# Two transformer blocks in one kernel: the branch mixing over both PSUM halves, and a sub-layer norm moved into an attention pipeline

## The edit

Mixing: even steps use psG, odd steps psA. TensorE waits for the end of step m-2 instead of m-1. The first step makes both gates before it needs the split branches, and TensorE no longer waits for the other engines' phase end before it. ScalarE splits the next step's first weight block before the logarithm of this step, and VectorE its low part before the minimum. The chunks of `mixed` are split within the last step, all but the last one, and c_o's first product waits for them chunk by chunk.

Norm: head n-1's squares, sum, root, Newton step and gain are made in units 4n+1 to 4n+3 of the attention pipeline (each head has four units), its split in unit 4n+4; only the last head (and the split of the one before) is left behind the last unit. The norm uses N_t, B_r and bank 2 of psA, and writes its low part to B_ql, from which b_o reads.

```diff
-        def product(par, wslot, k0, xh, xl, tok, ks=KC, bank=None, ready=None, free=None):
+        def product(par, wslot, k0, xh, xl, tok, ks=KC, bank=None, ready=None, free=None, ps=psG):
...
-                out = place(par)[:, b, 0:hi - lo] if bank is None else psG[:, bank + b, 0:hi - lo]
+                out = place(par)[:, b, 0:hi - lo] if bank is None else ps[:, bank + b, 0:hi - lo]
...
-        def product_by_chunks(par, wslot, k0, xh, xl, tok, ready=None, free=None):
+        def product_by_chunks(par, wslot, k0, xh, xl, tok, ready=None, free=None, low=n_lo):
...
-                    pe.wait_ge(n_lo, ready + k + 1)
+                    pe.wait_ge(low, ready + k + 1)
...
-        def project(name, tok, r0, xh, xl, between=None):
+        def project(name, tok, r0, xh, xl, between=None, ready=None):
...
-                    product(j, s, j * KC, xh, xl, tok)
+                    if ready is not None and 2 * b + j == 0:
+                        product_by_chunks(0, s, 0, xh, xl, tok, ready=ready, low=x_lo)
+                    else:
+                        product(j, s, j * KC, xh, xl, tok)
...
+            if n >= 3:
+                pe.wait_ge(l_t, n - 2)
...
+        def sub_sums(n):
+
+            pe.wait_ge(b_exp, min(8 * n + 16, 2 * B_UNITS))
+            pe.wait_ge(l_sq, n + 1)
+            pe.matmul(psA[:, 2, :], ones, B_sq[:, 0:SEQ], start=True, stop=True).then_inc(l_ss, 1)
...
                 b_scores(u + 1)
             if qi == 0 and n + 1 < KC:
                 b_sums(n + 1)
+            if qi == 3 and n:
+                sub_sums(n - 1)
             if qi < 2 and n + 1 < KC:
                 b_product(n + 1, 1, qi)
             if qi == 1 and n + 1 < KC:
                 b_sum(u - 1)
         b_sum(B_UNITS - 1)
-        for n in range(KC):
-            pe.wait_ge(l_sq, n + 1)
-            if n >= 4:
-                pe.wait_ge(l_t, n - 3)
-            pe.matmul(psA[:, n % 4, :], ones, B_t[:, n % 2, 0:SEQ], start=True, stop=True).then_inc(l_ss, 1)
+        sub_sums(KC - 1)
         pe.wait_ge(o_lo, 2 * KC)
-        project("b_o", SEQ, 136, O_hi[:, :, META:], O_lo[:, :, META:])
+        project("b_o", SEQ, 136, O_hi[:, :, META:], B_ql)
...
-        over()
-
-
-        def mix(m, first=False):
+
+
+        phases += 1
+        pe.drain().then_inc(s_phase, 1)
+
+
+        def mix(m, ps, wait=True, first=False):
+
+            gate = lambda s: product(0, s, 0, xhi[:, :, META:], xlo[:, :, META:], SEQ, bank=s, ps=ps)
             pe.wait_ge(w_split[0], use("c_mix", m, 0) + 1)
+            if wait:
+                pe.wait_ge(x_end, m - 1)
+            gate(0)
+            if first:
+                pe.wait_ge(w_split[1], use("c_mix", m, 1) + 1)
+                gate(1)
+                pe.wait_ge(x_lo, 12)
+            product(0, 0, KC, X_ah, X_al, SEQ, ks=4, bank=2, ps=ps)
             if not first:
-                pe.wait_ge(x_end, m)
-            product(0, 0, 0, xhi[:, :, META:], xlo[:, :, META:], SEQ, bank=0)
-            product(0, 0, KC, X_ah, X_al, SEQ, ks=4, bank=2)
-            pe.wait_ge(w_split[1], use("c_mix", m, 1) + 1)
-            product(0, 1, 0, xhi[:, :, META:], xlo[:, :, META:], SEQ, bank=1)
-            product(0, 1, KC, X_hh, X_hl, SEQ, bank=3)
-
-        pe.wait_ge(x_lo, 12)
-        mix(0, True)
-        repeat(pe, 1, 8, mix)
-        pe.wait_ge(x_lo, 12 + KC)
+                pe.wait_ge(w_split[1], use("c_mix", m, 1) + 1)
+                gate(1)
+            product(0, 1, KC, X_hh, X_hl, SEQ, bank=3, ps=ps)
+
+        def two_mixes(i):
+            mix(2 * i, psG)
+            mix(2 * i + 1, psA)
+        mix(0, psG, wait=False, first=True)
+        mix(1, psA, wait=False)
+        repeat(pe, 1, 4, two_mixes)
                 mm = pe.transpose(psA[:, b + c // 4, (c % 4) * P:(c % 4 + 1) * P], E_x[:, c, tok], ident)
             mm.then_inc(e_tr, 1)
-        project("c_o", SEQ, 272, xhi[:, :, META:], xlo[:, :, META:], between=route)
+        project("c_o", SEQ, 272, xhi[:, :, META:], xlo[:, :, META:], between=route, ready=12)
...
+        def sub_square(n):
+
+            act.wait_ge(b_o, 4 * n + 4)
+            act.wait_ge(b_ss, min(KC + n + 3, 2 * KC))
+            act.activation(B_sq[:, 0:SEQ], B_o[:, n, 0:SEQ], ACT.Square).then_inc(l_sq, 1)
+
+        def sub_root(n):
+            act.wait_ge(l_ss, n + 1)
+            act.wait_ge(b_t, min(KC + n + 3, 2 * KC))
+            if n:
+                act.wait_ge(l_t, n)
+            own.done(act.activation(B_r[:, 0:SEQ], psA[:, 2, :], ACT.Ln, scale=1.0 / P, bias=EPS))
+            act.activation(B_r[:, 0:SEQ], B_r[:, 0:SEQ], ACT.Exp, scale=-0.5).then_inc(l_root, 1)
+
+        def sub_high(n):
+            act.wait_ge(l_t, n + 1)
+            act.activation(O_hi[:, n, META:], N_t[:, 0:SEQ], ACT.Copy).then_inc(o_hi, 1)
+
         square(KC, 0, T)
         root(KC, inner_banks, T)
         roped_high(KC)
                 roped_high(KC + n + 1)
             if u + 1 < B_UNITS:
                 b_exps(u + 1)
+            if qi == 0 and n >= 2:
+                sub_high(n - 2)
             if qi == 0 and n + 1 < KC:
                 root(KC + n + 1, inner_banks, T)
             b_turned(u)
+            if qi == 1 and n:
+                sub_square(n - 1)
+            if qi == 3 and n:
+                sub_root(n - 1)
             if qi == 2 and n + 3 < KC + 2:
                 b_weights(n + 3)
             if qi == 3 and n + 2 < KC:
                 square(KC + n + 2, n % 2, T)
-        for n in range(KC + 1):
-            if n < KC:
-                if n == 0:
-
-                    act.wait_ge(b_o, 32)
-                else:
-                    act.wait_ge(l_ss, n)
-                if n >= 2:
-                    act.wait_ge(l_ss, n - 1)
-                act.activation(B_t[:, n % 2, 0:SEQ], B_o[:, n, 0:SEQ], ACT.Square).then_inc(l_sq, 1)
-                act.wait_ge(l_ss, n + 1)
-                if n >= 2:
-
-                    act.wait_ge(l_t, n - 1)
-                r = B_raw[:, n % 2, 0:SEQ]
-                own.done(act.activation(r, psA[:, n % 4, :], ACT.Ln, scale=1.0 / P, bias=EPS))
-                act.activation(r, r, ACT.Exp, scale=-0.5).then_inc(l_root, 1)
-            if n >= 1:
-                act.wait_ge(l_t, n)
-                act.activation(O_hi[:, n - 1, META:], B_p[:, (n - 1) % 2, 0, 0:SEQ], ACT.Copy).then_inc(o_hi, 1)
+        sub_high(KC - 2)
+        sub_square(KC - 1)
+        sub_root(KC - 1)
+        sub_high(KC - 1)
...
+        def inner_high(c):
+            act.wait_ge(x_end, c + 1)
+            act.activation(xhi[:, c, META:], X_m[:, c, :], ACT.Copy).then_inc(x_hi, 1)
+
+        def mix(m, ps, first=False, nxt=None):
             own.body(m, 2)
             g = GC + 44 + 4 * m
             b = 0 if nxt else m + 1
-            act.wait_ge(g_done, G0 + g + 3)
-            if not isinstance(m, int) or m:
-
+            if first:
+                act.wait_ge(g_done, G0 + g + 2)
+            else:
+                high(nxt or "c_mix", b, 0, g + 2)
+                act.wait_ge(g_done, G0 + g + 3)
                 act.wait_ge(x_end, m)
-            softplus_log(X_t[:, :, :], psG[:, 0:2, :]).then_inc(x_l, 1)
+            softplus_log(X_t[:, :, :], ps[:, 0:2, :]).then_inc(x_l, 1)
+            if first:
+                high("c_mix", b, 0, g + 3)
+            if nxt:
+                for c in range(2):
+                    inner_high(c)
             act.wait_ge(x_m, m + 1)
             act.activation(X_t[:, :, :], X_t[:, :, :], ACT.Exp).then_inc(x_s, 1)
-            high(nxt or "c_mix", b, 0, g + 2)
+            if nxt:
+                for c in range(2, KC - 1):
+                    inner_high(c)
             high(nxt or "c_mix", b, 1, g + 4)
-        mix(0)
-        repeat(act, 1, 7, mix)
-        mix(7, "c_o")
+
+        def two_mixes(i):
+            mix(2 * i, psG)
+            mix(2 * i + 1, psA)
+        mix(0, psG, first=True)
+        mix(1, psA)
+        repeat(act, 1, 3, two_mixes)
+        mix(6, psG)
+        mix(7, psA, nxt="c_o")
         own.end(8)
-        for c in range(KC):
-            if c == 0:
-                act.wait_ge(x_end, KC)
-            act.activation(xhi[:, c, META:], X_m[:, c, :], ACT.Copy).then_inc(x_hi, 1)
+        inner_high(KC - 1)
...
+        def sub_norm(n):
+
+            dve.wait_ge(l_root, n + 1)
+            if n:
+                dve.wait_ge(o_lo, KC + n)
+            t = N_t[:, 0:SEQ]
+            newton(B_r[:, 0:SEQ], psA[:, 2, :], (t, t), P)
+            dve.scalar_tensor_tensor(out=t, in0=B_o[:, n, 0:SEQ], scalar=gains[:, QG + 2:QG + 3], in1=B_r[:, 0:SEQ],
+                                     op0=ALU.mult, op1=ALU.mult).then_inc(l_t, 1)
+
+        def sub_low(n):
+            dve.wait_ge(o_hi, KC + n + 1)
+            dve.tensor_tensor(B_ql[:, n, :], N_t[:, 0:SEQ], O_hi[:, n, META:].bitcast(F32), ALU.subtract).then_inc(o_lo, 1)
         b_key_read(0)
         b_key_scale(0)
                 b_key_rope(n + 1)
             if qi == 2 and n + 3 < KC + 2:
```

(61 more changed lines are left out.)

## The computation

```python
# block one: each head's output (8 heads, 128 wide) is normed before the output projection
o = rmsnorm(o, b_subln_g[j]) * (1.0 - lam_init)
h = h + merge_heads(o).astype(h.dtype) @ b_w_o[j]
...
# block two: two gates, two projected branches
mixed = jax.nn.sigmoid(gate_a) * y_a + jax.nn.sigmoid(gate_h) * y_h
h = h + mixed @ w_o[layer]
# gate_a, gate_h: u @ w_in (1024 deep); y_a: o_a @ w_attn_out (512 deep); y_h: o_h @ w_hgrn_out (1024 deep)
```

## Baseline

| what | value |
|---|---|
| time, median of 3 runs | 2981.73 us (2981.59 to 2986.43) |
| time of the profiled execution | 2988.53 us |
| its span | 2986.9 us |
| TensorE matmul busy | 2681.5 us (90%) |
| VectorE busy | 1376.7 us (46%) |
| ScalarE busy | 917.3 us (31%) |
| mean granted TensorE clock | 0.929 |
| DMA, mean over the span | 127 GB/s |

### One profiled run, no edit

The page is one execution under the profiler, slowest core; times in us unless marked ns, Lnnn a source line. Parts: engine busy times, 40 slices in busy tenths (PEclk is TensorE's granted clock), DMA queues, the critical chain, the costliest instruction groups (busy, mean ns, idle before and its releaser), DMA issues. The chain is left out here.

```text
span 2986.9 us, 42430 instructions
## 1 busy us (share of the span) xinstructions
PE 2681.5 (90%) x17186; PEld 2116.3 (71%) x17186; DVE 1376.7 (46%) x2227; ACT 917.3 (31%) x1395; POOL 60.7 (2%) x168
## 2 busy tenths in 40 slices
PE   7999989999996997799999798999688879999994
PEld 6888879999975885578887677888566645454441
DVE  4222225555586776555555556888422332121112
ACT  3333333222243444322223344555222311111111
POOL 0101000000000000000000000000000000000001
PEclk9999989999998996899999898999789989999996
DMA  2010112222221010122222110111122359999995
GB/s 106 34 36 28 43 40 86 85 98 87 96 71 39 33 43 29 56 89 104 89 97 72 43 45 29 70 56 53 50 74 77 144 231 423 423 422 423 423 423 197
DMA packets 55972, 378.25 MB, mean 127 GB/s; under 512 B 6448, under 2 KB 6464, under 8 KB 13888
## 3 DMA queue, kind: packets, MB, share of 16 engines
q1 hardware_dynamic: 51552, 361.10, 31.3%
q0 software_dynamic: 4320, 15.73, 1.4%
HBM read 365.80 MB, written 11.01 MB: 126 GB/s over the span
## 5 line engine op out<-in xcount | busy, mean ns | idle before, releaser
L509 PE MATMUL psG<-xhi,whi 128*128 128x264 f32 (+1 forms) x1352 | 465.5, 344 | 54.6 <-DVE wlo L1802 27.1
L510 PE MATMUL psG<-xlo,whi 128*128 128x264 f32 (+1 forms) x1352 | 455.0, 337 | 0.0
L511 PE MATMUL psG<-xhi,wlo 128*128 128x264 f32 (+1 forms) x1352 | 452.7, 335 | 0.0
L1802 DVE TENSOR_TENSOR wlo<-raw,whi 128x2048 fp32r<-128x2048 f32 (+2 forms) x144 | 311.5, 2169 | 82.9 <-ACT whi L1267 82.4
L1267 ACT ACTIVATE whi<-raw 128x2048 fp32r<-128x2048 f32 (+2 forms) x144 | 259.8, 1809 | 264.3 <-PE psG L511 142.3
L509 PEld LDWEIGHTS psG<-xhi,whi 128*128 128x128 f32 x1352 | 269.4, 199 | 96.8 <-DVE wlo L1802 30.2
L510 PEld LDWEIGHTS psG<-xlo,whi 128*128 128x128 f32 x1352 | 269.4, 199 | 22.9 <-issue 1.4
L511 PEld LDWEIGHTS psG<-xhi,wlo 128*128 128x128 f32 x1352 | 268.5, 199 | 22.6
L2593 DVE SCALAR_TENSOR_TENSOR E_s<-psA,E_l 128x512 f32<-128x512 f32 x17 | 11.8, 692 | 371.1 <-ACT E_l L1553 371.1
L1202 PE MATMUL psA<-E_rawF,E_xg 128*64 128x512 f32 x816 | 178.0, 592 | 0.8 <-DVE E_xg L2572 0.8
L1947 DVE TENSOR_TENSOR h<-h,psG 128x512 f32<-128x512 f32 (+1 forms) x152 | 102.2, 691 | 103.2 <-PE psG L511 102.6
(11 more groups left out here) (444 smaller groups left out, 5231.9 us busy)
## 6 DMA issues: line engine op xcount, KB each, us to landing
E_rawF<-in_w_moe SPq DMA_DIRECT2D x102, 1024.0 KB, 21.1
E_rawB<-in_w_moe SPq DMA_DIRECT2D x68, 1024.0 KB, 17.9
raw<-in_w_mlp SPq DMA_DIRECT2D x64, 1024.0 KB, 4.8
E_rawD<-in_w_moe SPq DMA_DIRECT2D x34, 1024.0 KB, 24.5
raw<-in_w_c_h SPq DMA_DIRECT2D x16, 1024.0 KB, 4.9
y_rows<-E_y POOLq DMA_DIRECT2D x17, 512.0 KB, 7.9
raw<-in_w_a_qkv SPq DMA_DIRECT2D x8, 1024.0 KB, 4.9
raw<-in_w_b_kv SPq DMA_DIRECT2D x8, 1024.0 KB, 4.8
```

What stands on the lines that cost most here:

```text
L509: pe.matmul(out, whi[:, wslot, wt], xh[:, k, lo:hi], start=(k == 0), stop=False)
L510: pe.matmul(out, whi[:, wslot, wt], xl[:, k, lo:hi], start=False, stop=False)
L511: mm = pe.matmul(out, wlo[:, wslot, wt], xh[:, k, lo:hi], start=False, stop=(k == ks - 1))
L1802: dve.tensor_tensor(wlo[:, s, 0:tiles * P], raw[:, s, 0:tiles * P], whi[:, s, 0:tiles * P].bitcast(F32), ALU.subtract).then_inc(w_split[s], 1)
```

## Timing with the edit

New time over old: 0.978, so faster.

The changed kernel takes 2919.77 us (median of 4 runs, 2911.72 to 2924.53) against 2982.77 us before: a ratio of 0.978, 95% interval 0.9764 to 0.9795, so it is faster by 2.2%, 63 us. The time lies inside the stated range of 2892 to 2921 us, near its upper end. The profiled execution of the changed kernel, 2911.72 us, is its fastest; the one before, 2988.53 us, is above its median. The two traces are thus 77 us apart, 14 us more than the medians, and about 13 us of that stands in stages that the change does not touch (10.2 us of it ahead of the first output of the attention).

What follows compares the result with a forecast made beforehand. It took TensorE's waits for chains of ScalarE and VectorE to set the end in both stages. Norm 14 us net plus mixing 62 us gave 76 us saved: 2906 us, 2892 to 2921 in 8 of 10 cases.

Steps and rivals of the forecast that it cites:

- The steps of the mixing: Mixing: with weights split early and the other PSUM half, a step takes 19.5 us instead of 25.5, saving 42 us.
- The first step: Mixing: the first step's gates, 48 matmuls of 11 us, fit into TensorE's 13.9 us wait, saving 11 us.
- the end of the stage: End of mixing: six of eight splits done early and seven chunks of c_o's first product run ahead, saving 9 us.
- What the norm saves behind the attention: Behind the attention: the norm loop of 40.2 us shrinks to about 9.5 us for one head, saving 31 us.
- What the norm costs within the attention: Attention pipeline: the norm adds 2.5 us on each of seven heads, 17 us back, leaving net 14 us.
- most fits into VectorE's gaps: Attention pipeline: most of the norm's 4.3 us a head fits VectorE's gaps, as VectorE works 15.9 of 24 us.
- The way to a slower kernel that the forecast named: Norm delays seven heads by 5 us each (35 us), mixing steps take 30 us: about 3000 us; slower had chance 0.02.

## Review

### Why the prediction was right on the whole and wrong on the norm

The main cause of the measured gain is the mixing: with the norm loop put back behind the attention and only the mixing changed, the kernel took 2913.3 us, a ratio of 0.977 (0.974 to 0.980), against 0.978 (0.976 to 0.980) for the whole change. The forecast of 2906 us was 14 us too low, and the miss is in the norm: by the traces the mixing gave 66 us for a forecast of 62, and the norm -1 for a forecast of +14. That the time still lies in the stated range, by 1 us, is in part luck: the mixing gave 4 us that the forecast had left out, and without them it would have been outside.

- **The steps of the mixing, forecast at 19.5 us instead of 25.5, 42 us in all: right.** They took 19.5 us at a granted clock of 1.00, and seven of them became 41.8 us shorter. The forecast rested on the rate of a stage where TensorE never waits (110 matmuls in 25 us), and the stage did reach that rate. It takes both parts of the edit. With the first weight block split late again, the steps took 25.8 us on average and TensorE waited 3.9 us for the weights, as in the kernel before, although the second PSUM half was in use (about 40 us slower than the whole change). With the weights early but one half only, TensorE waited 2.2 us for the sum and a step took 23.1 us on average (26 us slower). The two waits lay one over the other: taking away the shorter one alone gave nothing.
- **The first step, forecast at 11 us, and the end of the stage, forecast at 9 us: right.** The traces give 13.4 and 10.4 us. The gates fit into the old wait of 13.9 us. In the kernel before, the first 11 of their matmuls ran at 0.43 us each instead of 0.23, some 2.3 us more; that part was hidden there too, and the forecast had left it out. The whole mixing gave 66 us by the traces, for a forecast of 62.
- **What the norm saves behind the attention, forecast at 31 us: right.** It fell from 40.2 to 9.5 us, 30.7.
- **What the norm costs within the attention, forecast at 2.5 us a head, 17 us: half of what it was.** This is the mis-sized term. The stretch from the first to the last copy of the attention's outputs took 188.9 us in the kernel before, 185.8 us with only the mixing changed, and 221.0 us with the norm inside: 32 to 35 us, 4.6 to 5.0 us for each of seven heads. So the norm nets -1 to -4 us by the traces, not +14, and nothing that the times can tell: 2913.3 us without the move, 2919.8 with it.

The step that failed was "most fits into VectorE's gaps", drawn from VectorE's 15.9 busy of 24 us. Those gaps were not free time. They were waits within one chain: scores, maxima, exponentials, weights, turning, outputs. What is put between two links of it on VectorE delays the next link. The changed kernel's trace shows the place. VectorE's timeline, then ScalarE's:

```profile
1073.14 0.70 DVE L1905 TENSOR_TENSOR B_raw<-psG,N_r 128x528 f32<-128x528 f32 x1
1075.59 0.69 DVE L1857 TENSOR_SCALAR N_t<-psA 128x512 f32<-128x512 f32 x1 [1.74 <-ACT B_r L1532]
1076.31 0.69 DVE L1858 TENSOR_TENSOR N_t<-N_t,B_r 128x512 f32<-128x512 f32 x1
1077.04 0.69 DVE L1859 TENSOR_TENSOR N_t<-N_t,B_r 128x512 f32<-128x512 f32 x1
1077.77 0.69 DVE L1860 SCALAR_TENSOR_TENSOR B_r<-N_t,B_r 128x512 f32<-128x512 f32 x1
1078.49 0.75 DVE L2176 SCALAR_TENSOR_TENSOR N_t<-B_o,gains,B_r 128x512 f32<-128x512 f32 x1
1079.16 0.78 DVE L2148 TENSOR_REDUCE stat<-psA 128x1 f32<-128x272 f32 x2
...
1079.69 0.49 ACT L1495 ACTIVATE B_p<-psA,stat 128x272 f32<-128x272 f32 x1 [3.60 <-DVE stat L2148]
```

The next unit's scores were complete when TensorE stopped, at 1075.66 (3.69 us ahead of its next matmul at 1079.35). Their maxima start only at 1079.16, behind a wait of 1.74 us for the norm's root and five instructions of 3.6 us; ScalarE then waits 3.60 us for them. With only the mixing changed, the same maxima waited for the scores instead:

```profile
1069.61 0.79 DVE L2156 TENSOR_REDUCE stat<-psA 128x1 f32<-128x272 f32 x2 [0.97 <-PE psA L856]
```

VectorE had about 1 us to spare at this spot, and the norm asks for 5.3.

The same is seen once more at the end of the attention, where no next key exists and nothing shares the bank. VectorE and TensorE in the changed kernel, then TensorE with only the mixing changed:

```profile
1190.45 0.69 DVE L1857 TENSOR_SCALAR N_t<-psA 128x512 f32<-128x512 f32 x1 [4.54 <-ACT B_r L1532]
...
1194.02 0.28 DVE L2164 COPY B_o<-psG 128x128 f32<-128x128 f32 x1
...
1194.45 2.77 PE L878 MATMUL psG<-B_wt,B_vt 128*128 128x128 f32 x10 [4.26 <-DVE B_o L2164]
...
1165.20 2.77 PE L876 MATMUL psG<-B_wt,B_vt 128*128 128x128 f32 x10 [0.47 <-DVE B_o L2172]
```

VectorE copies the outputs only behind the norm of the head before, and TensorE, which needs their place, waits 4.26 us instead of 0.47. The last four copies span 14.2 us there, and 9.3 us with only the mixing changed.

That VectorE's work is the main cost, and not the PSUM bank that the norm shares with the next key, two kinds of runs show as well. Leaving out the four Newton instructions in the pipeline gave 24.7 us of the pipeline back and 25 us of the time (2895.0 us). TensorE's wait at the shared bank, 3.7 us in each of five heads, fell to 0.8 us with that, but taking away this wait alone gave nothing: with the bank released after the norm's first instruction it was 0.8 us too and the pipeline took 231.6 us, and with a product moved ahead of the wait 236.1 us, against 221.0. Of the 35 us some 25 are thus the Newton instructions. That is more than their own 20 us (2.9 a head); the granted clock over the pipeline was 0.96 without them and 0.88 with them, but no run tells that share apart. How the other 10 us divide between the gain, the low part, the wait for the root, ScalarE's four instructions a head and the sum on TensorE was not tried.

- **The way to a slower kernel that the forecast named, a fully serial norm together with late weights in the mixing at half the clock: one part came.** The norm's share, 35 us, did come about (32 to 35 by the traces); the mixing's did not, its steps fell to 19.5 us.

The medians moved by 63 us, while the traced parts give 66 - 1 to 66 - 4. This agrees within the spread of the runs.

### What to carry to other kernels

The busy share of an engine in a pipelined stage does not say what it can take on. Read the place where the new work will stand: what waits there, for how long, and who waits for the instruction behind it. The room is the wait just ahead of that instruction (here 1 us, for 5.3 us of norm). Where an engine is paced by another one, look where its idle time will go before you take a wait away; here it came back at other places (231.6 us against 221.0). Where two waits of unequal length end at the same instruction, as the weights (3.9 us) and the sum (2.2 us) did, both had to go together. The clock came back with them, from 0.90 to 1.00: a step became 6.0 us shorter for 3.9 us of standing still.

### What the runs showed of the hardware

Nearly the same idle time on TensorE went with different lengths of the attention, by where it lay: 34.7 us of idle time in 221.0 us at a mean granted clock of 0.88, and 36.9 us in 231.6 at 0.85 once the shared bank was given back early. There, shorter stands of 1.27, 1.77 and 1.30 us were followed by a clock of 0.50 on a product that VectorE waited for, 6.8 us in four heads, though the longest wait had gone.

The clock's fall is also not the same each time. With one PSUM half, two neighbouring steps with stands of 2.13 and 2.19 us took 22.0 us at a clock of 1.00 and 23.5 us at 0.93. The Trainium skill says in "TensorE: Matmul & The Clock Gate", under "What's actually happening", that the number of matmuls at the lower clock varies from run to run of the same kernel, with the phase of the activity monitor at the kernel's start. These traces agree: the attention's first copy of outputs, ahead of which nothing was changed in seven of the eight traced kernels, came between 976.3 and 990.3 us in these seven, and the mean granted clock up to it was 0.95 in the earliest and 0.93 in the latest. One profiled execution can thus be off by some 10 us in a stage that nobody touched, and spans of a stage within one trace (188.9 against 221.0) tell more than a difference of two whole executions.
